# Sample attention with outputs on partitions and page loads split between SyncE and ScalarE, in a hybrid decoder layer

## Chip, cores and metric

One NeuronCore of a Trainium2 chip. The metric is the device time of one execution in microseconds (us); three executions of the kernel before were timed, and one more was profiled. Engines are named as in the profile: PE (TensorE), DVE (VectorE), ACT (ScalarE), POOL (GpSimd), SP (SyncE).

## What is computed

One layer of a hybrid decoder, run with the same weights for a prompt (1 x 256 tokens) and for 8 samples of 8 tokens each, which have 2048 cached positions in pages of 128. All is float32. Cut to what matters here:

```python
u = x @ w_in
# group A: convolution over time, width 31, per channel
y = conv_lin(glu(u)) ; A = silu(layer_norm(y))
# group B: attention with three branches
p_cmp = masked_softmax(q @ k_cmp - slope * dist)          # block means of the cache
score = where(forced, 1e4, sum_over_group(p_cmp))         # 16 of the 33 blocks of 64 are chosen
p_sel = masked_softmax(q @ k_sel - slope * dist, chosen)
p_win = masked_softmax(q @ k_win - slope * dist, window)
B = g0 * (p_cmp @ v_cmp) + g1 * (p_sel @ v_sel) + g2 * (p_win @ v_win)
# group C: retention (chunked), per-head norm, gate
h = layer_norm(alpha * x + concat(A, B, C) @ w_out)
y = layer_norm(alpha * h + moe(h) + gated_embedding)      # 4 of 32 experts
```

## The kernel before

The kernel is one program with the instructions of each engine written out by hand in order; engines meet through semaphores. PSUM's eight banks go round: `jobs()` (line 118) numbers every bank use, job n has bank n % 8, `open_bank` waits until the job eight before was freed, `full` and `freed` wait for a job's result and for its taking.

The stages in time: the projection of x (to 122 us), transposes to rows (to 130), attention of the samples (130 to 263), attention of the prompt (263 to 331), retention and the convolution's norm (331 to 376), `w_out`, norm and router (376 to 480), then the experts, whose weights (32 x 12 MB) stream from HBM through SP's queue (480 to 1460), and the last norm.

**Samples, in four pairs p = 0..3.** The 128 partitions of a pair are 2 samples x 2 key groups x 4 heads x 8 tokens. S is 128 x 2688: 512 window columns, 128 new ones, 2048 cached ones. For each pair:

1. PE makes the scores (`sample_scores`, line 601: six banks, each with two matmuls for the two samples, in the two column halves of the array) and those of the compressed blocks.
2. DVE adds distances and masks (`add_bias`, 1407), takes the maximum of the first 576 columns (1425), does the compressed branch (`compressed`, 1429), waits for the PE's `imp` job (importance, a matmul that sums over heads) and chooses blocks (`select`, 1444): the mask is added over 2048 columns (1457), the maximum is taken over 2112 (1458).
3. ACT takes exponents with sums (`exp_s`, 1122, line 1126). DVE turns each sum into a factor, gate / sum (`factor`, 1461), and ACT multiplies S by it (`scale_s`, 1129, line 1132).
4. PE transposes S in 21 blocks (`pt` jobs, line 640, all recorded at 542), and ACT and DVE copy them to PT in turns (lines 1145, 1480 to 1482).
5. PE makes the scores of the next pair, and then the output of this one (`sample_output`, 618): per sample 22 matmuls accumulate, the values (128 x 128) stationary and 64 columns of PT moving. The next pair's importance stands between the two samples' halves. DVE copies the output to mixT (1487 to 1494).

All matmuls are recorded at line 539, all transposes at 542; a float32 matmul gives two records.

**Loads.** The samples' cached pages (16 pages of 128 KB per sample, addresses from the page table) are loaded by POOL for samples 0 to 3 and by SP for 4 to 7 (`page_loader`, 396: four registers are loaded, then four DMAs are issued, four times). SP's order (lines 435 to 454): the pages of the compressed means for samples 0 to 7 (two buffers, freed by DVE's `cache_means`, 1358), then, when all eight means are done (`batch_means`), the pages of samples 4 and 5 into the same two buffers; when the output of pair 0 is full the windows of 4 and 5, the pages of 6 and 7; then later windows and weights, each behind the output of a pair. DVE's means of samples 6 and 7 (1472, 1476) stand between its steps for pair 0.

**POOL** does the convolution from 128 us on (lines 1998 to 2006: 240 multiplies and adds, one waiting for the other), and afterwards issues output DMAs (2007 to 2026).

**Prompt** (lines 729 to 736, 1543 to 1560): nine steps; each makes the scores of the next two heads, the output of the two before, and transposes. **Retention** (743 to 798): for three chunks attention matmuls `att`, outputs `ro`, states `rS`; then PE transposes the convolution's result (`cv`, line 779). Before the first of these PE waits for POOL's last convolution step (line 778). After the chunks `ri` (32 matmuls with the samples' states) and `rS_s`, then `ple` and the transposes `mx`.

Of the kernel before, what the change touches and what calls it, by code (L numbers as in the profile page):

```python
# [10 lines left out]
D, NPR, NB, TS = 1024, 256, 8, 8  # L11
# [106 lines left out]
def jobs():  # L118
# [5 lines left out]
    for p in range(4):  # L124
        out += [("pt", p, q) for q in range(6)]
# [5 lines left out]
    out += [("pcv",)] + [("pc", qi, g) for qi in range(2) for g in range(2)]  # L131
# [21 lines left out]
def build(nc, A, O):  # L153
# [11 lines left out]
    with ctx:  # L165
# [105 lines left out]
        S, Qbd, Vnew = su.take(2688), su.take(NB, 64), su.take(128)  # L271
# [59 lines left out]
        w_in_here, cmp_here, sel_here = many("w_in_here", 4), many("cmp_here", 2), many("sel_here", NB)  # L331
        batch_means = sem("batch_means")
# [7 lines left out]
        s_max, s_exp, s_fac, s_scaled = sem("s_max"), sem("s_exp"), sem("s_fac"), sem("s_scaled")  # L340
# [78 lines left out]
        def _(sp):  # L419
# [19 lines left out]
            sel_load(page_loads, 5)  # L439
# [4 lines left out]
            sel_load(page_loads, 7)  # L444
# [92 lines left out]
        def _(pe):  # L537
# [63 lines left out]
            def sample_scores(p):  # L601
                for c in range(6):
                    job = ("sw", p, c)
                    open_bank(pe, job)
                    for b2 in range(2):
                        b = 2 * p + b2
                        pe.wait_ge(sel_here[b], 16 * (NPG + 1))
# [25 lines left out]
            for p in range(4):  # L633
                for q in range(6):
                    job = ("pt", p, q)
                    open_bank(pe, job)
                    pe.wait_ge(s_scaled, 2 * p + (1 if q == 0 else 2))
# [16 lines left out]
                sample_output(p, 0)  # L654
# [11 lines left out]
            def prompt_scores(qi, hh):  # L666
                i, g = hh % 4, hh // 4
                gp = slice(g * 64, g * 64 + 64)
# [1489 lines left out]
```

## Time and profile before

| what | us |
|---|---|
| three executions | 1478.73, 1484.25, 1488.49 |
| median | 1484.25 |
| the profiled execution | 1493.66 |
| its span, first to last instruction | 1492.0 |
| PE busy in the span | 1365.1 (91%) |
| DVE / ACT / POOL busy | 522.2 / 225.2 / 248.8 |
| mean granted clock of TensorE | 0.927 of full |

The rows below come from the profiled execution; its times count from the span's start. A busy PE is not PE at its peak: matmuls are pipelined and their ends are modelled. Idle time of an engine that nothing waits for costs nothing.

### The profile page before, as it was taken

To read this page: it belongs to the slowest core of one execution; us is meant where nothing else is said; L and a number is where in the kernel's file an instruction comes from. 1 tells how busy PE (TensorE), PEld (TensorE's weight loads), DVE (VectorE), ACT (ScalarE), POOL (GpSimd) and SP (SyncE) were. 2 spreads that over 40 slices of the span, in tenths; PEclk is the share of its full clock that TensorE was granted. 3 is DMA by queue.
4 is the path that set the end of the run, shared out by engine and by line. 5 is a ranking of instruction groups with operands and counts; after the bars stand their busy time and mean duration, and the time that the engine had idled before them with its cause. 6 is when DMAs were issued, how large, how long until landed. Compare 5 with 4: busy or idle time off the path is not lost.

```text
span 1492.0 us, 20460 instructions
## 1 busy us (share of the span) xinstructions
PE 1365.1 (91%) x6319; PEld 594.3 (40%) x6320; DVE 522.2 (35%) x985; ACT 225.2 (15%) x384; POOL 248.8 (17%) x384
## 2 busy tenths in 40 slices
PE   5996588898998899999999999999999999999972
PEld 3674467564453333333333333333333333333320
DVE  0147753666484122223232231332123322232333
ACT  0012321440120100111011110101011101111102
POOL 5405989830030000000000000000000000000000
PEclk9998787566989999999999999999999999999986
DMA  9985372251454999999999999999999999999971
GB/s 351 370 290 161 107 246 120 114 151 55 166 201 194 417 415 418 418 411 413 417 409 404 403 416 408 401 394 417 405 411 381 418 418 404 368 417 419 417 306 37
DMA packets 118870, 488.00 MB, mean 327 GB/s; under 512 B 17586, under 2 KB 42755, under 8 KB 84947
## 3 DMA queue, kind: packets, MB, share of 16 engines
q1 hardware_dynamic: 102674, 449.33, 76.1%
q0 software_dynamic: 10160, 23.91, 4.8%
q10 hardware_dynamic: 5984, 14.11, 2.7%
q8 instruction: 28, 0.46, 0.1%
q14 instruction: 24, 0.19, 0.0%
HBM read 494.20 MB, written 9.47 MB: 338 GB/s over the span
## 4 chain that ended last, share of the span: by engine, by line
PE 82%; DVE 7%; DMA 4%; issue 2%; SPq 2%; ACT 1%; ACTq 1%; DVEq 0%; POOL 0%; POOLq 0%
PE psum L539 76%; PE psum L542 6%; DMA early<-in_w_down 2%; DMA arena<-in_w_in 1%; DMA arena<-in_w_up 1%; SPq L405 1%; ACTq L1095 1%; DVE arena L1361 1%; SPq L472 0%; DVE arena L1458 0%; DVE arena L1457 0%; DVE arena L1332 0%; DVE arena L1510 0%; ACT arena L1126 0%; DVE arena L1506 0%
## 5 line engine op out<-in xcount | busy, mean ns | idle before, releaser
L539 PE MATMUL psum<-arena 128*64 128x512 f32 (+11 forms) x2862 | 659.8, 536 | 42.1 <-DMA arena<-in_w_in 17.8
L539 PE MATMUL psum<-early,arena 128*64 128x512 f32 (+1 forms) x1928 | 456.0, 600 | 7.6 <-issue 6.1
L539 PEld LDWEIGHTS psum<-arena 128*64 128x64 f32 (+5 forms) x2862 | 286.4, 167 | 381.8 <-issue 323.9
L539 PEld LDWEIGHTS psum<-early,arena 128*64 128x64 f32 (+1 forms) x1928 | 148.0, 140 | 281.3 <-issue 275.7
L1916 DVE SCALAR_TENSOR_TENSOR arena<-psum,arena 128x1024 f32<-128x1024 f32 (+1 forms) x96 | 122.7, 1280 | 232.7 <-PE psum L539 232.7
L2043 POOL DMA_INDIRECT arena<-h_dram,arena x32 | 32.5, 1017 | 906.3 <-PE psum L542 840.1
L542 PE MATMUL psum<-arena 128*128 128x128 f32 (+4 forms) x797 | 121.0, 300 | 40.8 <-ACT arena L1132 32.1
L1902 DVE COPY arena<-arena 128x3 f32 (+1 forms) x32 | 5.4, 169 | 418.6 <-ACT y_part L1260 418.6
L542 PEld LDWEIGHTS psum<-arena 128*128 128x128 f32 (+4 forms) x797 | 94.7, 151 | 105.7 <-issue 92.5
L539 PE MATMUL psum<-y_part 64*128 64x512 f32 (+1 forms) x444 | 122.0, 639 | 11.7 <-DVE arena L1916 5.4
L2005 POOL TENSOR_SCALAR arena<-arena,conv_w 128x256 f32<-128x256 f32 (+1 forms) x120 | 86.2, 719 | 11.8
L1255 ACT ACTIVATE arena<-psum 128x1024 f32<-128x1024 f32 x27 | 27.6, 1024 | 364.2 <-PE psum L539 364.2
L539 PEld LDWEIGHTS psum<-y_part 64*128 64x128 f32 (+1 forms) x444 | 31.5, 170 | 98.1 <-issue 98.1
L1361 DVE TENSOR_REDUCE arena<-early 128x32 f32<-128x2048 f32 x16 | 35.8, 2279 | 94.8 <-DMA early<-in_pages 94.8
L2006 POOL TENSOR_TENSOR arena<-arena 128x256 f32<-128x256 f32 (+1 forms) x120 | 65.8, 548 | 10.0
L1260 ACT ACTIVATE y_part<-psum 128x512 f32<-128x512 f32 x37 | 21.6, 597 | 236.7 <-PE psum L539 236.7
L1869 DVE TENSOR_TENSOR arena<-psum,arena 128x512 f32<-128x512 f32 x37 | 25.6, 692 | 71.4 <-issue 45.2
L1332 DVE COPY arena<-psum 128x128 f32<-128x128 f32 (+5 forms) x62 | 26.3, 436 | 33.5 <-PE psum L542 18.1
L1276 ACT ACTIVATE arena<-arena 128x512 f32<-128x512 f32 x27 | 17.0, 631 | 112.3 <-DVE arena L1876 112.3
L1230 ACT ACTIVATE arena<-psum 128x1024 f32<-128x1024 f32 x32 | 32.7, 1022 | 7.1 <-PE psum L542 7.1
L1252 ACT ACTIVATE arena<-psum 128x2048 f32<-128x2048 f32 x5 | 9.4, 1877 | 134.2 <-PE psum L539 134.2
L1880 DVE SCALAR_TENSOR_TENSOR arena<-arena 128x512 f32<-128x512 f32 (+1 forms) x32 | 24.8, 776 | 3.6
(219 smaller groups left out, 564.9 us busy)
## 6 DMA issues: line engine op xcount, KB each, us to landing
early<-in_w_up SPq DMA_DIRECT2D x128, 1024.0 KB, 14.3
arena<-in_w_up SPq DMA_DIRECT2D x128, 1024.0 KB, 13.1
arena<-in_w_down SPq DMA_DIRECT2D x64, 1024.0 KB, 12.8
early<-in_w_down SPq DMA_DIRECT2D x64, 1024.0 KB, 13.9
early<-in_pages SPq DMA_DIRECT2D x160, 128.0 KB, 3.1
arena<-in_w_in ACTq DMA_DIRECT2D x23, 512.0 KB, 7.2
arena<-in_pages POOLq DMA_DIRECT2D x32, 128.0 KB, 6.8
early<-in_pages POOLq DMA_DIRECT2D x32, 128.0 KB, 6.6
```

What stands on the lines that cost most here:

```text
L539: return TE.matmul(out, lhsT, rhs, start=start, stop=stop, skip_group_check=True)
L542: return TE.transpose(out, in_, ident[0:in_.shape[0], 0:in_.shape[0]])
L1230: SE.activation(x_sb.rearrange("p (a k) n -> p a (k n)", a=2), psum[:, 6:8, :], ACT.Copy).then_inc(x_ready, 1)
L1255: SE.activation(hidden[:, 0].rearrange("p (b n) -> p b n", b=2), psum[:, 0:2, :], ACT.Copy).then_inc(hu_ready, 1)
L1332: last = VE.tensor_copy(dst, src)
L1361: last = VE.tensor_reduce(cm[:, b, kind].rearrange("p (a b) -> p a b", b=2), cmp_slot[:, b % 2, :, kind].rearrange("p a (b s) -> p a b s", ...
L1869: VE.tensor_tensor(gg[:, :, cols], turned[:, :, 0:HALF], bias[:, 0].unsqueeze(2).to_broadcast([128, 8, HALF]), ADD)
L1880: VE.scalar_tensor_tensor(out=u, in0=u, scalar=1.0, in1=g, op0=ADD, op1=MUL).then_inc(dve_loop, 6)
L1916: return VE.scalar_tensor_tensor(out=a, in0=psum[0:M, at:at + 2, :], scalar=gate_now[0:M, m], in1=a, op0=MUL, op1=ADD)
L2005: seen(GE.tensor_scalar(tmp, src(t), conv_w[:, k, t:t + 1], None, MUL))
L2006: seen(GE.tensor_tensor(dst, dst, tmp, ADD))
L2043: pool.indirect_dma_start(out=xg, out_offset=None, in_=h_dram, in_offset=bass.IndirectOffsetOnAxis(ap=listed[:, i:i + 1] if i else slots[: ...
```

## The change

- **Fused mask and maximum.** In `select` the mask's addition and the maximum over 2048 columns become one DVE instruction; the maximum of the 64 new columns is taken by a small reduce ahead of it.
- **Factors on outputs.** `scale_s` is gone: PE transposes the exponents as they are. `factor` keeps gate / sum in `fac_pair`, and DVE applies it to the outputs (`combine_output`: three instructions over 128 x 128).
- **Values move.** In `sample_output` PT (64 columns) is stationary and the values (128 columns) move; the two samples alternate and lie in the two column halves. Window, compressed and chosen branches have columns of their own; the new values have two buffers with zeros (two more memsets). The next importance comes after 14 of 23 pairs of matmuls. The output then lies with queries on partitions, so PE transposes it (`turn_output`), in the next pair behind the first `pt` job, and DVE copies that.
- **Pages.** The pages of samples 5 and 7 are issued by ACT, four at a time: eight after the copies of pair 0 (pair 1), four after the compressed exponents of pair 1 (2), four after the long exponents of pair 1 (2). SP keeps 4 and 6.
- **Alternation elsewhere.** In the prompt's scores and outputs and in `att`, `ro` and `ri` matmuls that lie in different halves of the array now alternate.

```diff
+        def four_pages(eng):
+            regs = [eng.alloc_register(f"four{n}") for n in range(4)]
+
+            def load(b, k, here):
+                at, dst = b * NPG + k * 4, sel_slot[b].rearrange("p a b c -> p (a b c)")
+                eng.load(regs, page_ids[0:1, at:at + 4])
+                for n, reg in enumerate(regs):
+                    page = eng.snap(reg, min_val=0, max_val=A["pages"].shape[0] - 1)
+                    eng.dma_start(dst[:, k * 1024 + n * 256:k * 1024 + n * 256 + 256],
+                                  A["pages"][bass.ds(page, 1), :, 256:512].rearrange("a p n -> (a p) n")).then_inc(here, 16)
+            return load
...
                 cmp_load(b)
             sp.wait_ge(batch_means, NB)
             sel_load(page_loads, 4)
-            sel_load(page_loads, 5)
             full(sp, ("o", 0))
             window_load(sp, 4)
             window_load(sp, 5)
             sel_load(page_loads, 6)
-            sel_load(page_loads, 7)
...
+                        pe.wait_ge(sel_here[b], 16 if b in (5, 7) else 16 * (NPG + 1))
+                        if b in (5, 7):
+                            pe.wait_ge(odd_here[b // 2 - 2], 16 * NPG)
...
-            def sample_output(p, b2):
-
-                job, cols, b = ("o", p), half[b2], 2 * p + b2
-                out = ps(job)[:, cols]
-                mm(out, vcr[0:32, b2], PT[0:32, 21, cols], True, False)
-                for t in range(21):
-                    v = (win[:, b % 4, 1, t * 128:t * 128 + 128] if t < 4 else
-                         Vnew if t == 4 else sel_slot[b][:, t - 5, 1])
-                    last = mm(out, v, PT[:, t, cols], False, t == 20)
+            def sample_output(p, values, at):
+
+                for n, (v, rows, t) in enumerate(values):
+                    for b2 in range(2):
+                        mm(ps(("o", p))[half[b2], at * 128:at * 128 + 128], PT[rows, t, half[b2]], v(b2), n == 0, n == len(values) - 1)
+
+            def part_of_output(p, values, begin, end):
+
+                for n in range(begin, end):
+                    v, rows, t = values[n]
+                    for b2 in range(2):
+                        last = mm(ps(("o", p))[half[b2], 128:256], PT[rows, t, half[b2]], v(b2), n == 0, n == len(values) - 1)
                 return last
...
+            def turn_output(p):
+                freed(pe, ("o", p))
+                open_bank(pe, ("oT", p))
+                close(turn(ps(("oT", p))[:, 0:128], o_rows), ("oT", p))
...
                         last = turn(ps(job)[0:32, 128:256], pgc)
                     close(last, job)
+                    if p and q == 0:
+                        turn_output(p - 1)
                 if p < 3:
                     sample_scores(p + 1)
                     sample_cmp(p + 1)
...
+                sample_output(p, window_values(p), 0)
+                sample_output(p, [(lambda b2: vcr[0:32, b2], slice(0, 32), 21)], 2)
+                chosen = chosen_values(p)
                 if p < 3:
+                    part_of_output(p, chosen, 0, 8)
                     sample_importance(p + 1)
-                close(sample_output(p, 1), ("o", p))
-                if p < 3:
+                    close(part_of_output(p, chosen, 8, 17), ("o", p))
                     sample_values(p + 1)
+                else:
+                    close(part_of_output(p, chosen, 0, 17), ("o", p))
+            turn_output(3)
...
+                for b2, t in enumerate((TSK, TWK)):
+                    for g in range(2):
+                        gp = slice(g * 64, g * 64 + 64)
+                        last = mm(ps(pair[g])[:, 256 * b2:256 * b2 + Kq], uT[gp, TQ + i, tokens], uT[gp, t, 0:Kq], True, True)
+                        if b2:
+                            close(last, pair[g])
...
+                out = [ps(job)[g * 64:g * 64 + 64, 0:128] for g in range(2)]
+                for g in range(2):
+                    mm(out[g], vcp[0:4, g * 64:g * 64 + 64], pcT[0:4, 8 * qi + i + 4 * g], True, False)
+                for b2 in range(2):
+                    for k in range(qi + 1):
+                        for g in range(2):
+                            last = mm(out[g], kvR[:, k, 3 + 2 * b2, g * 64:g * 64 + 64], PTp[:, (2 * n + g) % 4, b2 * (qi + 1) + k], False,
                                       b2 == 1 and k == qi)
...
+                open_bank(pe, ("ri", z))
+            for hp in range(2):
+                for b in range(NB):
+                    for z in range(2):
+                        job, hh = ("ri", z), 2 * hp + z
                         last = mm(ps(job)[0:64, hh * 64:hh * 64 + 64], q_wide[head(hh), hh // 2, b],
                                   s_in[head(hh), hh // 2, b], b == 0, b == NB - 1)
-                close(last, job)
+                        if hp and b == NB - 1:
+                            close(last, job)
...
+                freed(pe, ("oT", p))
...
-            def scale_s(p, n):
-                a, b = ((0, 576), (576, 2688))[n]
-                act.wait_ge(s_fac, 2 * p + n + 1)
-                SE.activation(S[:, a:b], S[:, a:b], ACT.Copy, scale=fac[:, n + 1:n + 2]).then_inc(s_scaled, 1)
-
...
-                scale_s(p, 0)
+                if p in (1, 2):
+                    pages_of(2 * p + 3, 2, odd_here[p - 1])
                 exp_s(p, 1)
-                scale_s(p, 1)
+                if p in (1, 2):
+                    pages_of(2 * p + 3, 3, odd_here[p - 1])
                 if p:
                     full(act, ("o", p - 1))
                 take(("vc", p), (vcr[0:32], ps(("vc", p))[0:32, 0:256].rearrange("p (a b) -> p a b", a=2)))
                 for q in (0, 2, 4):
                     take(("pt", p, q), (PT[:, 4 * q:4 * q + 4], ps(("pt", p, q)).rearrange("p (a b) -> p a b", a=4)))
+                if p == 0:
+                    act.wait_ge(batch_means, NB)
+                if p < 2:
+                    for k in range(2):
+                        pages_of(2 * p + 5, k, odd_here[p])
...
+            VE.memset(Vnew[64:128, 0], 0.0)
+            VE.memset(Vnew[0:64, 1], 0.0)
...
-                seen(VE.tensor_tensor(blocks, blocks, selb.unsqueeze(2).to_broadcast([128, 32, 64]), ADD))
-                seen(VE.tensor_reduce(mx[:, 2:3], S[:, 576:2688], AX, MAXOP))
-                VE.tensor_scalar(nmx[:, 2:3], mx[:, 2:3], -1.0, None, MUL).then_inc(s_max, 1)
+                seen(VE.tensor_reduce(mx[:, 2:3], S[:, 576:640], AX, MAXOP))
+                seen(VE.tensor_tensor_reduce(blocks, blocks, selb.unsqueeze(2).to_broadcast([128, 32, 64]), 1.0, mx[:, 2:3], ADD, MAXOP, mx[:, 3:4]))
+                VE.tensor_scalar(nmx[:, 2:3], mx[:, 3:4], -1.0, None, MUL).then_inc(s_max, 1)
...
-                VE.tensor_scalar(f, f, gs[:, p, 2 - n:3 - n], None, MUL).then_inc(s_fac, 1)
+                seen(VE.tensor_scalar(f, f, gs[:, p, 2 - n:3 - n], None, MUL))
+
+            def combine_output(p):
+                job = ("o", p)
+                full(dve, job)
+                seen(VE.tensor_scalar(o_rows, ps(job)[:, 0:128], fac_pair[:, p, 0:1], None, MUL))
+                seen(VE.scalar_tensor_tensor(out=o_rows, in0=ps(job)[:, 128:256], scalar=fac_pair[:, p, 1:2], in1=o_rows, op0=MUL, op1=ADD))
+                VE.tensor_tensor(o_rows, ps(job)[:, 256:384], o_rows, ADD).then_inc(bank_free[bank(job)], 1)
+
...
+            def take_output(p):
...
             for p in range(4):
-                factor(p, 1)
...
                     cache_means(7)
                 if p:
-                    full(dve, ("o", p - 1))
+                    take_output(p - 1)
...
                 take(("pt", p, 5), (PT[:, 20], b[:, 0:128]), (PT[0:32, 21], b[0:32, 128:256]))
+                factor(p, 1)
                 if p < 3:
...
+                combine_output(p)
+            take_output(3)
```

## Rows read from the trace of the kernel before

**Rows 1.** Windows: length, busy us (PE, PEld, DVE, ACT, POOL), clock, DMA share, GB/s.
```profile
245.00:263.00 18.00, 17.32 (x88) 17.05 (x89) 0.48 (x2) 0.36 (x1) 16.18 (x21) 0.58 0.00 1
...
520.00:1440.00 920.00, 915.75 (x4282) 310.43 (x4278) 248.82 (x337) 104.67 (x123) 27.71 (x28) 1.00 1.01 408
```

**Rows 2.** Chain of waits, 122 to 330 us: start, us, engine, line.
```profile
150.84 4.40 DVE arena L1361 x2
...
186.40 3.92 DMA arena<-in_windows
...
209.30 2.16 ACT arena L1126 x2
...
212.12 2.06 ACT arena L1132
214.32 3.50 PE psum L542 x18
...
231.35 2.30 DVE arena L1457
233.68 2.37 DVE arena L1458
...
245.68 17.70 PE psum L539 x88
```

**Rows 3.** Chain of waits, 300 to 490 us.
```profile
333.71 0.64 PE psum L542 x2
...
350.81 6.65 PE psum L539 x64
...
360.56 0.75 DVE early L1635
```

**Rows 4.** Timeline of POOL: start, us, line, operation, idle before.
```profile
229.55 0.92 POOL L2005 TENSOR_SCALAR arena<-arena,conv_w 128x256 f32<-128x256 f32 x1
...
231.38 3.06 POOL L2005 TENSOR_SCALAR arena<-arena,conv_w 128x256 f32<-128x256 f32 x1
...
304.01 0.32 POOL L2006 TENSOR_TENSOR arena<-arena 128x64 f32<-128x64 f32 x1
```

**Rows 5.** Timeline of DVE.
```profile
131.44 0.48 DVE L1391 MEMSET arena<- 128x512 f32 x1
...
220.06 0.69 DVE L1415 TENSOR_TENSOR arena<-psum,arena 128x512 f32<-128x512 f32 x1 [1.45 <-PE psum L539]
...
226.43 0.42 DVE L1442 TENSOR_SCALAR arena<-arena 128x32 f32<-128x32 f32 x1
229.10 0.19 DVE L1448 COPY arena<-psum 128x30 f32<-128x30 f32 x1 [2.25 <-PE psum L539]
...
285.75 0.28 DVE L1332 COPY arena<-psum 128x128 f32<-128x128 f32 x1
...
356.28 0.42 DVE L1589 TENSOR_TENSOR arena<-arena 64x256 f32<-64x256 f32 x1
```

**Rows 6.** Timeline of SP: the pages of samples 6 and 7.
```profile
188.15 25.46 SPq L405 DMA_DIRECT2D arena<-in_pages  x32
```

**Rows 7.** Timeline of ACT: exponents of pair 0, its slowest DMA issue.
```profile
19.36 1.81 ACTq L1088 DMA_DIRECT2D arena<-in_w_in  x1
...
150.88 2.06 ACT L1126 ACTIVATE arena<-arena 128x2112 f32<-128x2112 f32 x1 [7.48 <-DVE arena L1459]
```

**Rows 8.** DMA issues: count, KB each, median us to landing.
```profile
arena<-in_pages POOLq DMA_DIRECT2D x32, 128.0 KB, 6.8
...
arena<-in_pages SPq DMA_DIRECT2D x32, 128.0 KB, 2.1
```

**Rows 9.** Timeline of PE: two records are one matmul.
```profile
163.46 3.65 PE L539 MATMUL psum<-early,arena 128*64 128x512 f32 x16
...
198.71 3.74 PE L539 MATMUL psum<-arena,early 128*128 128x64 f32 x32
...
282.81 1.11 PE L539 MATMUL psum<-arena,y_part 128*64 128x128 f32 x4
```

More of the change, by code:

```diff
@@ L124, in jobs @@
     for p in range(4):
-        out += [("pt", p, q) for q in range(6)]
+        out += [("pt", p, 0)] + ([("oT", p - 1)] if p else []) + [("pt", p, q) for q in range(1, 6)]
         if p < 3:
@@ L130, in jobs @@
             out += [("imp", p + 1), ("vc", p + 1)]
-    out += [("pcv",)] + [("pc", qi, g) for qi in range(2) for g in range(2)]
+    out += [("oT", 3), ("pcv",)] + [("pc", qi, g) for qi in range(2) for g in range(2)]
     out += [("ps", 0, 0), ("ps", 0, 4)] + [("pct", qi, g) for qi in range(2) for g in range(2)]
@@ L745, in _ @@
                 for z in range(2):
-                    job = ("att", c, z)
-                    open_bank(pe, job)
-                    for hh in (z, z + 2):
-                        last = mm(ps(job)[0:M, hh * 128:hh * 128 + M], uT[head(hh), TRK + hh // 2, tok(c)],
-                                  uT[head(hh), TRQ + hh // 2, tok(c)], True, True)
-                    close(last, job)
+                    open_bank(pe, ("att", c, z))
+                for hh in range(RH):
+                    job = ("att", c, hh % 2)
+                    last = mm(ps(job)[0:M, hh * 128:hh * 128 + M], uT[head(hh), TRK + hh // 2, tok(c)],
+                              uT[head(hh), TRQ + hh // 2, tok(c)], True, True)
+                    if hh >= 2:
+                        close(last, job)
                 if c == 1:
@@ L758, in _ @@
                 for z in range(2):
-                    job = ("ro", c, z)
-                    open_bank(pe, job)
+                    open_bank(pe, ("ro", c, z))
                     freed(pe, ("att", c, z))
-                    for hh in (z, z + 2):
-                        out = ps(job)[0:M, hh * 64:hh * 64 + 64]
-                        last = mm(out, attT[0:M, hh, 0:M], rvR[0:M, c, hh * 64:hh * 64 + 64], True, c != 1)
-                        if c == 1:
-                            last = mm(out, q_dec[head(hh), hh // 2], S1[head(hh), hh // 2], False, True)
-                    close(last, job)
+                for hp in range(2):
+                    for z in range(2):
+                        hh = 2 * hp + z
+                        last = mm(ps(("ro", c, z))[0:M, hh * 64:hh * 64 + 64], attT[0:M, hh, 0:M], rvR[0:M, c, hh * 64:hh * 64 + 64], True, c != 1)
+                        if hp and c != 1:
+                            close(last, ("ro", c, z))
+                    if c == 1:
+                        for z in range(2):
+                            hh = 2 * hp + z
+                            last = mm(ps(("ro", c, z))[0:M, hh * 64:hh * 64 + 64], q_dec[head(hh), hh // 2], S1[head(hh), hh // 2], False, True)
+                            if hp:
+                                close(last, ("ro", c, z))
                 if c < 2:
@@ L785, in _ @@
             for z in range(2):
-                job = ("ri", z)
-                open_bank(pe, job)
-                for hh in (z, z + 2):
-                    for b in range(NB):
+                open_bank(pe, ("ri", z))
+            for hp in range(2):
+                for b in range(NB):
+                    for z in range(2):
+                        job, hh = ("ri", z), 2 * hp + z
                         last = mm(ps(job)[0:64, hh * 64:hh * 64 + 64], q_wide[head(hh), hh // 2, b],
                                   s_in[head(hh), hh // 2, b], b == 0, b == NB - 1)
-                close(last, job)
+                        if hp and b == NB - 1:
+                            close(last, job)
             for hp in range(2):
@@ L1486, in _ @@
                     select(p + 1)
-                src = ps(("o", p))[:, 0:128].rearrange("p (b g i t) -> p b g i t", b=2, g=2, i=4)
-                cols = slice(NPR + 16 * p, NPR + 16 * p + 16)
-                full(dve, ("o", p))
-                for g in range(2):
-                    gp = slice(g * 64, g * 64 + 64)
-                    last = VE.tensor_copy(mixT[gp, 2:6, cols].rearrange("p i (b t) -> p i b t", b=2),
-                                          src[gp, :, g].rearrange("p b i t -> p i b t"))
-                last.then_inc(bank_free[bank(("o", p))], 1)
+                combine_output(p)
+            take_output(3)
             def prompt_scores(n):
```

54 lines of the change are left out of this document (28 added, 26 removed).

## The prediction

> **What bounds the kernel now.** I read the windows first. From 520 to 1440 us the DMA engines are full (share 1.01, 408 GB/s) and PE is busy for 915.75 of 920 us [rows 1]: the experts' stream. The change touches nothing in it, so it can only start it earlier or later, and a gain ahead of it comes out one for one. The part that is changed lies between 130 and 361 us, and there I read the chain of waits. For one pair of samples it shows a ring with little overlap [rows 2]: the long exponents on ACT (2.16), a factor on DVE, the scaling on ACT (2.06), the transposes (3.50), the next scores, then DVE's mask (2.30) and maximum (2.37). Three more things end on it: DVE's means of samples 6 and 7 (4.40 each, the second behind the first), the landing of the windows of 4 and 5, which SP issues behind 32 pages, and the last pair's output (17.70). What the chain can't show is who stands just behind it. The timeline of POOL shows it: its convolution ends at 304.01 + 0.32 = 304.33 [rows 4], and PE first needs it at the transposes that begin at 333.71 [rows 3]. So the convolution has 29.4 us of slack there. That is the number that matters most.
>
> **The sum, step by step.** I follow the new order from one start of long exponents to the next; now they start at 150.88 [rows 7] and, for pairs 2 and 3, at 209.30 and 233.68 + 2.37 + 0.2 = 236.25 [rows 2].
>
> Memsets: 512 columns take 0.48 [rows 5], so two of 128 are 0.3 on DVE's path, no cover.
>
> Fused instruction: no row has it. Below, it takes one pass as the mask's addition does (2.30); above, the two passes that it replaces (4.67) [rows 2]; a loss has no ground, since above these two nothing is left to add. I take 2.33, as the row of the addition has the same operands, and 0.2 for the reduce over 64 columns. Mask and maximum go from 4.67 to 2.53: 2.1 per pair. Pair 0's exponents then start at 150.88 + 0.3 - 2.1 = 149.1.
>
> Pair 0 to 1: the scaling goes, but DVE's two means stand behind it, 2 x (4.40 + 0.2) = 9.2, to 158.3. Then DVE's copies (1.9, an estimate from 128x512 and smaller copies), the factor (0.6), and bias to compressed branch, 220.06 to 226.85 = 6.8 [rows 5]: 167.6. The importance follows at once (0.5): PE has then done 14 pairs of output matmuls, where now a whole sample stands before it (22 matmuls at 0.234 = 5.1 [rows 9]; in the shown pair DVE waits from 226.85 to 229.10 for it). The choice, 229.10 to 231.35 = 2.25 [rows 2, 5], and 2.7 for mask, maximum and sign: exponents of pair 1 at 173.1. ACT's eight pages after pair 0's copies start at 158.3 with the eighth mean and, at SP's 25.46 / 32 = 0.80 per page [rows 6], end at 164.7, before its first exponents are missed at about 165.6. The four after the compressed exponents lie in ACT's idle time before the long ones.
>
> Pair 1 to 2: exponents 2.16, then the transposes without factor and scaling. But four pages of sample 5 are issued behind those exponents: 4 x 0.80 = 3.2, and a landing of 2.1 (SP) to 6.8 (POOL) [rows 8], taken as 3, nearer to SP's row. The scores of pair 2 start at 173.1 + 2.2 + 6.2 = 181.5, where now they wait for the windows until 186.40 + 3.92 = 190.32 [rows 2]. SP's own 16 pages (158.3 + 12.8) and windows (+ 3.9) are there at 175. Queued behind the four pages on ACT are its copies of the transposes; they end near 182, before the output needs them. From scores to exponents: the first score 2.2 (217.82 to 220.06 [rows 2, 5]), 6.8, 0.5, 2.25, 2.7 = 14.5, so 196.0 (now 209.30). `combine_output`, three instructions at 0.28 [rows 5], lies beside the exponents, and `turn_output` costs one transpose, 0.2.
>
> Pair 2 to 3: the same with a landing of 4, because a 4 MB weight is issued just before: 2.2 + 3.2 + 4 + 14.5 = 23.9, so 219.9 (now 236.25). Pair 3 to its output: 2.2 + 3.6 + 0.2 + 0.8 = 6.8: 226.7.
>
> The last output: 44 matmuls took 17.70 at a granted clock of 0.58, that is mostly at 1.2 GHz [rows 1, 2]. Now 23 pairs with 128 moving columns. Lower end: pairs in the two column halves with 512 columns took 3.65 / 4 = 0.91 [rows 9], so 0.23 for 128: 5.3. Upper end: two such matmuls one after the other in one half took 1.11 [rows 9], so 0.55 each even for a pair: 12.7. I take 0.46, the lower one at the slower clock: 10.6. With combine and turn (1.2) that ends at 238.5, where now it ends at 263.38 [rows 2]: 24.9 gained, the bounds 22.8 and 30.2.
>
> Prompt: the matmuls of the two key groups alternate. A 1.11 for two in one half [rows 9] falls to 0.55 where they overlap; DVE's steps then bound most of the loop. I put 8 us, between 0 and 15. PE then comes to the transposes of the convolution at 238.5 + (333.71 - 263.38) - 8 = 300.8, and with all ends between about 288 and 311.
>
> **There POOL is late instead.** Its convolution has no step taken away, so it still ends at 304.33 [rows 4]. It is held while DVE masks: the operation beside the mask at 231.35 took 3.06 instead of 0.92 [rows 2, 4], and the fused instruction has the same operands. So the transposes start at about 304.5 instead of 333.71: 29.2 gained, however far below 304.5 the attention gets.
>
> Behind it: `ri` (6.65) halves to 3.3 by alternation, and DVE's norm until 356.70 [rows 5] takes its place: the update of the states ends 2.5 earlier than 360.56 + 0.75 [rows 3]. Below it is 0, above 3.3. The other alternations are below 0.5 and count nothing.
>
> Sum: 29.2 + 2.5 = 31.7. The profiled execution takes 1493.66 (span 1492.0 and 1.7 around it), so 1462.0 in its terms; it is 9.4 above the median of 1484.25, which gives 1452.6 for the median.
>
> The Trainium skill speaks against the split of the pages: "DMA: Bandwidth & Descriptors", section "Issuing engines are not separate DMA queues", says that issuing from several engines saves only the sequencer's time, usually small beside the transfer. By that, sample 5 would come no sooner, the scores of pair 2 would start near 188, PE would arrive at 307 and the time would be 1455. The trace does not bear it out: 0.80 of issue per page, while 128 KB at 408 GB/s are 0.32 [rows 1, 6]. "SBUF — State Buffer", "SBUF: two separate sides", says that a DVE instruction with two SBUF inputs locks GpSimd out for its whole length; by it the fused one holds POOL as before, and longer if it is longer.
>
> **Rivals.**
> - *The fused instruction takes both passes*, 4.67. For: a reduction beside a full output is unseen here. Against: one pass reads all it needs. POOL is held for 2.35 longer four times: 304.33 + 9.4 = 313.7; PE comes at 310. Gain 20.0 + 2.5: 1461.8.
> - *The fused instruction doesn't hold POOL.* Each hold now costs up to 3.06 - 0.92 = 2.14 [rows 4], four of them 8.6: the convolution ends at 295.8 and the attention is last, 300.8. Gain 32.9 + 2.5: 1448.9. Against: same operands.
> - *Pages are dear on ACT.* At its slowest issue, 1.81 [rows 7], a page costs 1.0 more: eight behind the exponents (8), each of the two eights takes 14.5 and overflows its gap (158.3 to 165.6 for the first, about 6.5 for the second: 7 + 8), the other fours theirs by 1 each: 25. PE comes at 326; gain 7.7 + 2.5: 1474.
> - *Slower.* The same place, with issues that wait for ACT's own queue: from 0.80 to X per page the path grows by 32X - 33, and beyond 2.15 us per page it passes what the change gives (333.71 + 2.5). At 2.75 it grows by 55, to 356: 20 lost, 1504. For: no row shows ACT issuing with addresses from registers. Against: SP does just that in 0.80.
>
> **How the numbers follow.** POOL last: 0.62. Two passes: 0.13. POOL free: 0.12. Dear pages: 0.06. Slower: 0.04. Pages no sooner: 0.03. One per cent, 15 us, is about what a measurement of this kernel tells from no change. Faster by more holds for all but the dear pages and the slower case: 0.90; within 1%: 0.06; slower: 0.04. The range goes from 1442 (POOL free with a quicker attention, or the spread of 5 us around the forecast) to 1466 (two passes and the same spread); the dear pages and beyond are left out.
>
> **What would show it.** In the new profile: PE waiting some us for POOL ahead of the transposes of the convolution, which start near 304; one DVE instruction of 2.3 per pair over 2048 columns, and POOL operations of 2 to 3 us beside it; exponents of pairs 1 to 3 near 173, 196 and 220; ACT's DMA issues at 0.6 to 0.9 each; an output of the last pair of about 10 us; the stream of the experts starting some 32 us earlier at an unchanged rate. It is wrong if the transposes of the convolution start after 308, if PE doesn't wait for POOL, or if the stream gives the time back.

## The result and the profile after

The kernel after takes 1464.94 us (median of ten timed runs, 1463.45 to 1466.97), the kernel before 1487.54 in ten runs beside it (1475.82 to 1492.64): a ratio of 0.9862, 95% interval 0.9835 to 0.9889. The forecast was 1452.6 with a range of 1442 to 1466: faster by over 1%, as expected, but by 22.6 us and not by 31.7 (three of these ten runs of the kernel before are the three whose median, 1484.25, the forecast started from). The profiled execution takes 1465.64 (span 1464.0), 28.0 less than that of before.

First PE, in the timeline of the kernel after (start, us, engine, line, operation, count, and idle time before with its releaser): the scores of pair 3, the last pair's output, the end of `ro` ahead of the convolution's transposes, these, and `ri`.

```profile
208.62 4.08 PE L551 MATMUL psum<-arena 128*64 128x512 f32 x14 [7.11 <-DMA arena<-in_pages]
...
230.96 5.54 PE L551 MATMUL psum<-arena 128*64 128x128 f32 x92 [0.73 <-DVE arena L1380]
...
298.85 2.56 PE L551 MATMUL psum<-arena 128*128 128x64 f32 x16 [0.93 <-DVE arena L1635]
305.01 0.69 PE L554 MATMUL psum<-arena 128*128 128x128 f32 x2 [3.59 <-POOL arena L2066]
...
321.08 3.57 PE L551 MATMUL psum<-early 64*64 64x64 f32 x61
```

The fourth line answers to 333.71 in [rows 3]: 28.7 earlier, and PE, done at 298.85 + 2.56 = 301.41, waits 3.59 for POOL, for which it did not wait before. The second line answers to the 17.70 of [rows 2], which ran at a granted clock of 0.56 where this ran at 1.00; the last answers to the 6.65 of [rows 3], and there the granted clock is 0.50 in both, so the halving is not the clock's. The timeline of POOL has the wait's other end, the last operation of the convolution, 0.6 later than in [rows 4], and the operation that stands beside the fused instruction of pair 0, which is held for 2.35, as one beside the mask was for 3.06 [rows 4]:

```profile
146.96 2.35 POOL L2066 TENSOR_TENSOR arena<-arena 128x256 f32<-128x256 f32 x1
...
304.63 0.32 POOL L2066 TENSOR_TENSOR arena<-arena 128x64 f32<-128x64 f32 x1
```

DVE's groups by line from 140 to 232 us (busy us, mean ns of one, idle before) have the fused instruction and the small reduction, where [rows 2] has 2.30 and 2.37:

```profile
L1508 DVE CUSTOM_DVE_ANT_1 arena<-arena 128x2048 f32<-128x2048 f32 x4 | 9.4, 2352 | 0.1
...
L1507 DVE TENSOR_REDUCE arena<-arena 128x1 f32<-128x64 f32 x4 | 0.9, 220 | 0.1
```

ACT's timeline has the four long exponents and its page issues between them, eight in 4.41, that is 0.55 each (SP took 0.80 [rows 6], and 0.72 for the 16 pages of sample 6 in this kernel):

```profile
148.96 2.06 ACT L1171 ACTIVATE arena<-arena 128x2112 f32<-128x2112 f32 x1 [6.27 <-DVE arena L1509]
159.26 4.41 ACTq L420 DMA_DIRECT2D early<-in_pages  x8
...
172.93 2.06 ACT L1171 ACTIVATE arena<-arena 128x2112 f32<-128x2112 f32 x1 [6.33 <-DVE arena L1509]
...
194.62 2.06 ACT L1171 ACTIVATE arena<-arena 128x2112 f32<-128x2112 f32 x1 [6.36 <-DVE arena L1509]
195.11 1.40 ACTq L420 DMA_DIRECT2D arena<-in_pages  x3
196.68 0.35 ACTq L420 DMA_DIRECT2D arena<-in_pages  x1
224.37 2.06 ACT L1171 ACTIVATE arena<-arena 128x2112 f32<-128x2112 f32 x1 [6.74 <-DVE arena L1509]
```

Behind the transposes, SP's queue gives four marks, since each of these transfers is issued when a stage ends (the update of the states, the transposes of the mixed rows, the first norm, the embedding gate). After:

```profile
329.05 0.40 SPq L471 DMA_DIRECT2D arena<-in_x_rows  x1
...
344.00 0.36 SPq L489 DMA_DIRECT2D arena<-in_ln  x1
...
382.94 4.39 SPq L505 DMA_DIRECT2D h_dram<-arena  x3
...
439.42 0.67 SPq L510 DMA_DIRECT2D early<-in_ln  x1
```

and before:

```profile
361.33 0.40 SPq L459 DMA_DIRECT2D arena<-in_x_rows  x1
...
375.20 0.36 SPq L477 DMA_DIRECT2D arena<-in_ln  x1
...
413.20 4.18 SPq L493 DMA_DIRECT2D h_dram<-arena  x3
...
468.25 0.68 SPq L498 DMA_DIRECT2D early<-in_ln  x1
```

The lead over before is 32.3, 31.2, 30.3, 28.8 at the four marks and 28.0 at the end: 3.6 are gained between the transposes and the first mark, and 4.3 are lost again behind it, a little in each stage. How much of that the change itself causes is taken up below.

### The profile page after: what moved, and what is told of

Its sections match the earlier page's. It is cut to its first block, busy times and chain, and to the rows that moved or that the text cites. A ratio compares the mean times of both kernels' runs of the same rounds, so it can differ in the third digit from the quotient of the medians.

```text
span 1464.0 us, 20510 instructions
## 1 busy us (share of the span) xinstructions
PE 1322.6 (90%) x6339; PEld 552.6 (38%) x6340; DVE 519.1 (35%) x1003; ACT 214.2 (15%) x376; POOL 248.2 (17%) x384
## 4 chain that ended last, share of the span: by engine, by line
PE 70%; POOL 11%; SPq 6%; DMA 5%; issue 4%; DVE 2%; ACT 1%; DVEq 0%; ACTq 0%; POOLq 0%
PE psum L551 65%; POOL arena L2065 6%; PE psum L554 5%; POOL arena L2066 5%; SPq L407 4%; DMA out_win_s<-y_part 2%; DMA early<-in_w_down 2%; DMA early<-in_pages 1%; DVE arena L1409 1%; DMA arena<-in_w_in 0%; SPq L404 0%; SPq L484 0%; DVE arena L1976 0%; POOL out_win_s L2081 0%; SPq L405 0%
## 5 line engine op out<-in xcount | busy, mean ns | idle before, releaser
L551 PE MATMUL psum<-arena 128*64 128x512 f32 (+9 forms) x2878 | 634.1, 531 | 56.5 <-DMA arena<-in_w_in 18.0
L551 PE MATMUL psum<-early,arena 128*64 128x512 f32 (+2 forms) x2056 | 462.2, 578 | 11.6 <-issue 8.7
L551 PEld LDWEIGHTS psum<-arena 128*64 128x64 f32 (+2 forms) x2878 | 262.2, 158 | 396.4 <-issue 345.5
L551 PEld LDWEIGHTS psum<-early,arena 128*64 128x64 f32 (+1 forms) x2056 | 154.5, 140 | 283.8 <-issue 276.2
L554 PE MATMUL psum<-arena 128*128 128x128 f32 (+5 forms) x801 | 122.8, 300 | 36.7 <-ACT arena L1171 9.6
L554 PEld LDWEIGHTS psum<-arena 128*128 128x128 f32 (+5 forms) x801 | 94.1, 150 | 104.5 <-issue 77.6
L1308 ACT ACTIVATE y_part<-psum 128x512 f32<-128x512 f32 x37 | 21.6, 597 | 236.4 <-PE psum L551 236.4
## 6 DMA issues: line engine op xcount, KB each, us to landing
arena<-in_w_down SPq DMA_DIRECT2D x64, 1024.0 KB, 13.3
```

The lines of the kernel that those rows point to most:

```text
L551: return TE.matmul(out, lhsT, rhs, start=start, stop=stop, skip_group_check=True)
L554: return TE.transpose(out, in_, ident[0:in_.shape[0], 0:in_.shape[0]])
```

## Experiments

Theory: POOL's convolution has taken the place of PE's path, 3.6 us ahead of it, so what lies ahead of 305 on PE's path is free, and the kernel before lost time there in some executions that the kernel after can't gain. Rivals: POOL's end isn't what ends the wait; the parts of the change are worth little in themselves; the time comes or goes in the experts' stream. All runs in one table, in us: when PE was done with what stands ahead of the transposes, when POOL's convolution ended, when the transposes began (all from the profile), and the median of the timed runs. The runs were made in groups, and the kernel before, run beside each, had medians from 1487.5 to 1490.2, so that differences of a few tenths between rows say nothing.

| kernel | PE | POOL | transposes | time (runs) |
|---|---|---|---|---|
| before | 333.6 | 304.3 | 333.6 | 1487.5 (10) |
| before_look | 317.7 | 304.0 | 317.7 | 1475.5 (1) |
| before_conv_two | 316.1 | 270.5 | 316.1 | 1485.0 (10) |
| after | 301.4 | 305.0 | 305.0 | 1464.9 (10) |
| after_look | 299.9 | 304.6 | 304.6 | 1465.4 (4) |
| after_plg_late | 288.7 | 304.7 | 304.8 | 1465.2 (4) |
| after_unfused | 308.1 | 303.1 | 308.1 | 1465.1 (4) |
| after_pages_sp | 311.5 | 304.6 | 311.5 | 1466.2 (4) |
| after_short_conv | 303.9 | 214.1 | 303.9 | 1462.6 (4) |
| after_conv_two | 299.2 | 270.7 | 299.2 | 1458.4 (4) |
| after_two_late | 290.3 | 270.6 | 290.3 | 1450.2 (6) |
| two_late_unfused | 295.9 | 270.2 | 295.9 | 1455.9 (4) |
| two_late_pages_sp | 305.8 | 271.2 | 305.8 | 1462.5 (4) |
| two_late_fours | 291.1 | 271.4 | 291.1 | 1451.3 (6) |

**What varies in the kernel before.** Both kernels profiled once more, without an edit.

> The kernel before, profiled once more. Its profiled execution took 1493.66 us, above all its timed runs (1476 to 1493), while the timed runs of the kernel after lie within 3.5 us. Theory: what varies in the kernel before lies in the stretch from 130 to 331 us, where PE's own path sets the time and which the kernel after hides behind POOL's convolution. Then this profile's span differs from 1492.0 by what differs ahead of the transposes of the convolution (333.71), above all in the last pair's output (17.70) and the prompt's loop, and from those transposes to the end it takes 1158.3 within 1 us. Rival: the variation lies in the stretch behind the transposes or in the experts' stream; then 1158.3 changes by as much as the span.

This execution took 1475.51 (span 1473.9), 18.1 less than the profiled one of before. The windows of both over the same work, the last pair's output and the prompt's loop (length, busy us of PE, PEld, DVE, ACT, POOL, then the granted clock, the DMA share, GB/s), first the execution that the prediction read:

```profile
245.68:263.38 17.70, 17.70 (x89) 17.21 (x89) 0.00 (x0) 0.00 (x0) 15.97 (x20) 0.56 0.00 1
263.38:333.60 70.22, 60.64 (x313) 43.49 (x312) 44.83 (x151) 33.97 (x106) 44.16 (x92) 0.60 0.41 134
```

then before_look:

```profile
246.55:256.97 10.42, 10.42 (x89) 10.09 (x89) 0.00 (x0) 0.00 (x0) 9.33 (x13) 1.00 0.01 2
256.97:317.70 60.73, 49.36 (x314) 35.06 (x312) 45.35 (x151) 33.96 (x106) 49.73 (x98) 0.75 0.35 102
```

and from its PE timeline the last output and the transposes:

```profile
246.55 10.42 PE L539 MATMUL psum<-arena 32*128 32x64 f32 x88 [0.73 <-DVE arena L1332]
...
317.74 0.44 PE L542 MATMUL psum<-arena 128*128 128x128 f32 x2
```

The same 44 matmuls (88 records) take 10.42 at a granted clock of 1.00, the level of 2.4 GHz, and 17.70 at 0.56, mostly at 1.2 GHz. In both, PE had waited 6.4 for ACT, transposed and waited 0.73 for DVE just before; before_conv_two below has 10.42 too. So of the step from 17.70 to the 5.54 of the kernel after, 7.3 are the clock's, and at a granted clock of 1.00 the change takes 10.42 to 5.54. The prompt's loop is 9.5 shorter (256.97 to 317.74 against 263.38 to 333.64), at 0.75 instead of 0.60. So 15.9 of the 18.1 lie ahead of the transposes, as the theory has it, but behind them it takes 2.2 less too, more than the 1 expected. POOL ended at 304.0, so in this execution its slack is 13.7 and not 29.4.

> The kernel after once more, as the mark for the runs beside it: 1465 us, between 1463 and 1467, with the transposes of the convolution at 305.0 within 0.5, since POOL's chain sets them. If PE's own path set the time, they would move from execution to execution by some us, as the time of the kernel before does.

1465.41, and the transposes at 304.64: PE came 1.5 earlier than in the other profile and POOL 0.4, and PE's wait for POOL is 1.1 longer.

**Who is last.** The weight that SP issues ahead of the late tables goes behind `w_out`:

```diff
-            sp.dma_start(w_plg, A["w_plg"]).then_inc(plg_in, 16)
             full(sp, ("o", 2))
...
             sp.dma_start(w_out, A["w_out"]).then_inc(wout_in, 16)
+            sp.dma_start(w_plg, A["w_plg"]).then_inc(plg_in, 16)
```

> The kernel after with the 4 MB weight of the embedding gate issued by SP behind w_out (near 237) instead of ahead of the late tables (193.05). Sample 7's last four pages, which ACT issued at 195.11 to 197.03 and which landed at 208.6, should then land 3 to 4 us after their issue, at 200.5: 8 us less on PE's path, which comes to the transposes of the convolution at 293.5. Theory: POOL holds them all the same, to 305, and the time stays at 1465 (1463.5 to 1466.5). Rival 1: PE's path sets the time in spite of the waits shown: 1457. Rival 2: the pages are late for another reason than the big load: the scores of pair 3 still start near 208.

```profile
197.67 6.40 PE L551 MATMUL psum<-arena 128*64 128x512 f32 x56
...
287.27 1.46 PE L551 MATMUL psum<-arena 128*128 128x64 f32 x16 [0.93 <-DVE arena L1635]
304.78 0.69 PE L554 MATMUL psum<-arena 128*128 128x128 f32 x2 [16.05 <-POOL arena L2066]
```

In this PE timeline the scores of pair 3 (first line) wait for no page any more, PE is done 12.7 earlier, and nearly all of it becomes wait for POOL: 1465.15. So the big load made the pages late, and PE's path was not the bound.

Then POOL's convolution shorter, first by leaving taps out:

```diff
-                    for t in range(1, CK):
+                    for t in range(1, CK // 2):
```

> The kernel after with 14 of the 30 taps left in each part of POOL's convolution (convolution results are not the reference's). Its end falls from 304.95 to about 212. Theory, POOL is last by 3.6 us: the transposes of the convolution start when PE comes, at 301.4, and the output rows that POOL issues behind the convolution have landed long before (0.8): 1464.9 - 3.6 - 0.8 = 1460.5, between 1458 and 1462; and the runs spread by more than 3.5 us, because PE's own path sets the time again. Rival 1, POOL isn't what ends the wait: 1465. Rival 2, POOL's operations hold DVE's in the prompt's loop: without them PE comes before 297 and the time is below 1456.

1462.59, outside the 1458 to 1462 expected, as PE came at 303.9 instead of 301.4; the four runs spread by 5.2, as expected. The chain of waits from 205 to 260 us has one long piece:

```profile
218.92 30.00 DMA early<-in_late
```

and the DMA issues of the same stretch (count, KB, median us to landing) name its cause:

```profile
out_win_s<-in_cache_win POOLq DMA_DIRECT2D x1, 4032.0 KB, 31.6
early<-in_late SPq DMA_DIRECT2D x1, 1220.0 KB, 30.0
```

POOL, done at 214, issues its 4 MB copy of the windows at 216.8, just ahead of SP's late tables, which land after 30.0 us instead of 5.2 in the kernel after; the prompt's masks wait for them, 13.28. From the transposes behind these masks to the convolution's, PE then takes 49.8 with no POOL operations beside it, at a granted clock of 0.83, where the kernel after takes 55.6 at 0.62. Rival 2 is not decided by that: after_plg_late, with POOL beside it, takes 53.2. A convolution that is shortened less avoids this. Each multiplication gets a second operation:

```diff
-                        seen(GE.tensor_scalar(tmp, src(t), conv_w[:, k, t:t + 1], None, MUL))
+                        seen(GE.tensor_scalar(tmp, src(t), conv_w[:, k, t:t + 1], 0.0, MUL, ADD))
```

POOL's groups by form from 126 to 306 us (busy us, mean ns of one, idle before), in the kernel after:

```profile
L2065 POOL TENSOR_SCALAR arena<-arena,conv_w 128x256 f32<-128x256 f32 x60 | 55.5, 924 | 5.9
...
L2065 POOL TENSOR_SCALAR arena<-arena,conv_w 128x64 f32<-128x64 f32 x60 | 28.8, 480 | 5.9
```

and in after_conv_two:

```profile
L2065 POOL TENSOR_SCALAR arena<-arena,conv_w 128x256 f32<-128x256 f32 x60 | 30.7, 512 | 5.9
...
L2065 POOL TENSOR_SCALAR arena<-arena,conv_w 128x64 f32<-128x64 f32 x60 | 19.1, 319 | 5.9
```

> The kernel after, whose convolution multiplies each tap with two operations in one instruction (times the weight, plus 0.0) instead of one, all computed as before. On POOL the first tap, which has two, takes 0.55 over 128x256 where the others, with one, take 0.92, and 0.39 against 0.48 over 128x64. If that is the number of operations: 60 x 0.37 + 60 x 0.09 = 28 us less, the convolution ends near 277, in the middle of the prompt's loop and not beside the loads ahead of it. Theory, POOL was last by 3.6 us and its output rows by 0.8 more: the transposes of the convolution start when PE comes (301.4, in the unfused kernel 308) and the time is 1465.4 - 4.4 = 1461, between 1458 and 1463. Rival 1: the first tap is short for another reason (no wait ahead of it, its place in memory), the convolution stays as long and the time at 1465. Rival 2: the earlier end sets off POOL's copy of the windows beside something else and PE comes later, as with the shortened convolution: 1463 to 1465.

The convolution ends 34 earlier, at 270.7, PE comes to the transposes at 299.2 and waits for nothing: 1458.43, 7.0 less than after_look, where 4.4 were expected. In the two profiles the transposes are 5.5 earlier, since PE itself came 0.8 earlier, and the spans differ by 4.7; where the rest of the 7.0 between the medians lies is not shown.

> Both: the convolution's multiplications with two operations each, and the 4 MB weight behind w_out. If POOL's end (305) and PE's arrival (301.4) are two paths of nearly one length, each edit alone gives 0 to 4 us, and both together what is left on the longer of the two: PE at 293.5 and POOL at 277 make 11.5 us and the output rows' 0.8: 1465.4 - 12.3 = 1453, between 1450 and 1456. If one of the two does nothing: 1461 or 1465.

1450.15, 15.3 less than after_look (12.3 expected), where the first edit alone gives 7.0 and the second 0.3, which is within the spread of its runs. The two paths are one behind the other, and what either edit is worth depends on the other. The control, the same convolution in the kernel before:

> Control: the kernel before with the two-operation convolution alone. POOL's end falls from 304 to about 277, and PE comes to the transposes between 317 and 334, so it waits for POOL in neither: no change within the spread of the kernel before, ratio 0.99 to 1.01, and its profile shows no wait for POOL. Rival, a shorter convolution helps by itself (less held beside it): ratio below 0.99.

Ratio 0.9992 (0.9965 to 1.0018): 34 us off POOL's chain show no gain there, and PE, at 316.1, doesn't wait for POOL. The interval would still hide 5 us.

**What the parts of the change are worth.** Mask and maximum as two instructions again, in the kernel after and in after_two_late:

```diff
-                seen(VE.tensor_tensor_reduce(blocks, blocks, selb.unsqueeze(2).to_broadcast([128, 32, 64]), 1.0, mx[:, 2:3], ADD, MAXOP, mx[:, 3:4]))
+                seen(VE.tensor_tensor(blocks, blocks, selb.unsqueeze(2).to_broadcast([128, 32, 64]), ADD))
+                seen(VE.tensor_reduce(mx[:, 2:3], S[:, 576:2688], AX, MAXOP))
```

> The kernel after with the mask's addition (2.30) and the maximum (2.37) as two instructions again, all else kept. They take 4.67 + 0.2 where the fused one and the small reduction take 2.35 + 0.3: 2.2 more per pair on the ring, 8.7 for four pairs. Theory, a gain that POOL hides in part: PE comes to the transposes at 301.4 + 8.7 = 310.1, POOL still ends at 305 (only the addition holds it, as the fused one does), so 5.1 are lost: 1470, between 1468 and 1472. Rival 1, the ring has slack at its page transfers (PE waits 1.5 and 7.1 us for them) and the pages don't shift with it: up to 8.6 of it is hidden and the time stays at 1465 to 1466. Rival 2, both instructions hold POOL: its convolution ends near 314 and the time is 1474.

> The version with the two-operation convolution and the late 4 MB weight (1450.2), with mask and maximum as two instructions again. What the fused instruction is worth where POOL hides nothing and no page transfer is waited for: 2.2 per pair, 8.7 for four: 1459, between 1456 and 1461. Rival, it is worth little in itself, as its undoing cost nothing in the kernel after: 1450 to 1452.

In the kernel after nothing is lost, 1465.06; the 1470 expected missed, and the time is that of Rival 1. Its mechanism holds in part. The scores of pair 3 wait 4.4 instead of 7.1 for their pages, and the last long exponents start 4.2 later (228.59 instead of 224.37), not 8.7. The last output then takes 7.31 instead of 5.54, and PE comes to the transposes 6.7 later. POOL hides 3.6 of this; the other 3.1 are gone by the end of the profile; why, no run tells.

In after_two_late 5.8 are lost (four runs from 1450.50 to 1459.05, so this is rough), and the transposes start 5.6 later. Of the 8.7 of the instructions alone (DVE's groups there still have 2.35 and 2.35), 7.5 reach the last long exponents, 220.63 instead of 213.17. So this ring passes nearly all of it on; 1.6 come back at the last output, which takes 5.54 at a granted clock of 1.00 instead of 7.13 at 0.76.

The pages of samples 5 and 7 by SP again (ACT's `pages_of` calls gone, `sel_load` of 5 and 7 back on SP, as in the kernel before):

> The kernel after with all pages of samples 5 and 7 issued by SP again, all else kept. Theory, the split is worth some us on PE's path, and POOL hides them: SP's 16 more pages at 0.72 push its windows of 4 and 5 from 171 to 182 and their landing to 188, so the scores of pair 2 start at 188 instead of 181.5; those of pair 3 wait for the windows of 6 and 7 until 212 instead of for ACT's pages until 208.6; PE comes to the transposes at 304 to 306 instead of 301.4, POOL at 305, and the time is 1465 to 1467. Rival, the split is what made the attention shorter: pair 3 starts later than 220, PE comes after 313 and the time is above 1470.

> The same version with the pages of samples 5 and 7 issued by SP again. With POOL last, the split was worth 0.8 us. Theory, POOL hid the rest: the scores of pair 2 start at 188 instead of 180.1 and those of pair 3 near 214 instead of 199.6, when SP's windows of 6 and 7 have landed; 14.5 more on PE's path: 1465, between 1460 and 1468. Rival, issuing from a second engine saves only the sequencer's time and the pages come no sooner: 1450 to 1452.

With POOL last the split is worth 0.8, within the spread of the runs; without POOL last it is worth 12.3 (1462.45). In two_late_pages_sp, PE's scores of pairs 2 and 3 wait for the windows, which SP issues behind its pages:

```profile
188.54 3.32 PE L553 MATMUL psum<-arena 128*64 128x512 f32 x9 [10.09 <-DMA arena<-in_windows]
...
216.25 4.12 PE L553 MATMUL psum<-arena 128*64 128x512 f32 x14 [5.79 <-DMA arena<-in_windows]
```

where after_two_late starts them at 180.1 and 199.5. SP's timelines have the issue of these windows, in two_late_pages_sp:

```profile
184.11 0.83 SPq L429 DMA_DIRECT2D arena<-in_windows  x2
...
212.41 0.83 SPq L429 DMA_DIRECT2D arena<-in_windows  x2
```

and in after_two_late:

```profile
170.81 0.83 SPq L429 DMA_DIRECT2D arena<-in_windows  x2
...
190.80 0.84 SPq L429 DMA_DIRECT2D arena<-in_windows  x2
```

The order of the queue is what the split buys: what SP issues behind its pages comes 13.3 and 21.6 earlier. This decides against the last rival of the prediction, by which the pages come no sooner: SP alone is still issuing pages for pair 2 at 183.9, where with the split all of them have landed by 180.1.

No run undoes the factors on the outputs, the moving values or the alternation by itself, so what each of these is worth is not shown.

**A further step.** ACT's last fours ahead of the exponents (in after_two_late):

```diff
                     pages_of(2 * p + 3, 2, odd_here[p - 1])
+                    pages_of(2 * p + 3, 3, odd_here[p - 1])
                 exp_s(p, 1)
-                if p in (1, 2):
-                    pages_of(2 * p + 3, 3, odd_here[p - 1])
```

> The version with both edits, and ACT's last four pages of samples 5 and 7 issued ahead of its long exponents instead of behind their start. ACT waits 6.7 us there for DVE, after four pages of 1.9; four more fit. The scores of pair 2 waited for those pages until 180.1; they then start when the transposes are done, near 178.6: 1.5 less: 1448.7, between 1447 and 1450.5. Rival, the fours delay the exponents or the pages land no sooner: 1450 to 1452.

1451.34 where 1448.7 was expected, and inside the rival's 1450 to 1452. The exponents of pairs 2 and 3 do start 1.0 and 0.6 earlier, but the last pair's transposes then take 4.07 instead of 3.37 (granted clock 0.50 and 0.61), its output 7.45 instead of 7.13 (0.72 and 0.76), and PE comes 0.8 later to the transposes of the convolution, so nothing of it arrives; the ranges of the runs overlap, so a difference from after_two_late isn't shown. Best of all is after_two_late: 1450.15 (1446.93 to 1451.16), 0.9737 of the kernel before (0.9707 to 0.9766).

## Why the prediction was right and wrong

*The step that failed* is the last one: "it is 9.4 above the median of 1484.25, which gives 1452.6 for the median". The forecast lets POOL set the start of the transposes, and the 9.4 was, as far as the profiles show, mostly time that PE lost ahead of them in the one execution that was read: of the 18.1 between it and before_look, 15.9 lie there. (No execution near the median was profiled, and beside the median of ten runs, 1487.54, the term would have been 6.1.) A time set by POOL doesn't shrink with PE's: in before_look PE came 15.9 earlier and POOL 0.3. With POOL's end, 304.5, plus what follows in the profile, the step before had the answer for every execution, 1462.0, within 5. The mistake stands already at "that is the number that matters most": 29.4 of slack in one execution, 13.7 in another. What the change can gain is that slack, so the gain is large where the kernel before is slow, and the kernel after varies by 3.5 us where the kernel before varies by 17. Of the 12.3 between forecast and median this step is 9.4. The other 2.9 (3.6 in the profiled execution) are what was lost behind the transposes, 4.3, and POOL's end, 0.5 later, less 1.1 that the update of the states gained beyond the forecast.

*The sum in the profiled execution's own time* held: 1462.0 against 1465.64. Point by point:

- Starts of the long exponents: 149.1, 173.1, 196.0, 219.9 expected, 148.96, 172.93, 194.62, 224.37 found. The last is off by the landing taken as 4 "because a 4 MB weight is issued just before": the pages, issued until 197.03, had landed at 208.62, after 11.6. The mechanism was right, as after_plg_late shows, and its size three times too small.
- The fused instruction: 2.33 and 0.2 expected, 2.35 and 0.22 found; it holds POOL as before. The rivals of two passes and of a free POOL fall.
- The last output: 10.6 expected, 5.54 found, near the lower bound of 5.3, at a granted clock of 1.00. The bounds held; the clock that was assumed did not (in the other profiles with the change this output takes up to 7.45).
- Pages on ACT: 0.80 expected, 0.55 found. The rival of dear pages and the slower one fall.
- PE's arrival: 300.8 expected, 301.4 found, by errors that cancel: 4.5 more at the exponents, 5.1 less at the output, 0.9 more in the prompt (a gain of 7.1, not 8).
- POOL last: 304.5 expected, 304.95 found, with 3.59 of wait. This was the main claim, and after_plg_late (16.05 of wait, same time) and after_conv_two (no wait, 7.0 less) show it.
- Behind it: 2.5 gained by `ri` expected, 3.6 found at the first mark, then 4.3 lost, which no step had: 1.1, 0.9 and 1.4 in the three stages between the marks and 0.8 in the stream. The losses of the first two stages recur. The stages take 13.9 and 37.9 to 38.0 in the three profiles without the change, 14.1 to 15.4 and 38.5 to 39.9 in all eleven with it.
  - First stage: PE waits 3.5 to 4.9 for DVE ahead of its 12 last transposes (0 to 0.8 without the change), and these then take 1.7 to 2.6 without their own waits: 2.56 at a granted clock of 0.50 in after_two_late, 1.45 at 1.00 in the kernel before. In the profiled execution of after there is also a wait of 0.8 for ACT, which waits for output rows that POOL now issues behind its convolution; but after_two_late has no such wait, and there the stage takes 15.0 all the same.
  - Second stage: the granted clock is 1.00 in the three profiles without the change and 0.94 to 0.98 with it.
  - The rest, 1.4 and 0.8, is no more than profiles of one kernel differ by: the third stage takes 55.1 to 55.9 without the change and 55.1 to 56.6 with it, at a granted clock of 0.88 in both before and after, and the stream 1021.3 to 1023.8 and 1021.4 to 1025.6.

*Open.* The time from the transposes to the end differs from profile to profile, 1154.8 to 1160.1, and a good part of it is the experts' stream (1021.3 to 1025.6 behind the last mark). It was at its shortest in after_pages_sp, two_late_pages_sp and after_unfused. So the 6.5 by which the transposes of after_pages_sp start later than those of after are 2.3 at the end of the two profiles, and 0.8 between medians whose runs overlap. No run tells why. Nor does any run tell why the clock is granted in one execution of the kernel before and not in another, or why it is lower behind the first mark in the kernel after.

## What to carry to other kernels

Before a profiled gain is turned into a median, ask which engine sets the time afterwards: the difference between the profiled execution and the median belongs to the engine that lost it, and goes if another one is last. Profile the kernel before more than once where its runs are wide, and read the slack of the next engine in each. An edit that is worth nothing alone may be worth 8 beside another, so two paths of nearly one length are best cut together.

## What the runs showed of the hardware

A multiplication on POOL took 924 ns over 128x256 with one operation and 480 to 513 with two (times the weight, plus 0.0), and 480 against 319 to 356 over 128x64. The added operation makes it shorter, and the convolution lost 34 us of 176 by it; why, no run tells. ACT issued a page whose address comes from a register in 0.55 to 0.62 where eight stand together (0.4 to 0.8 in the fours), SP in 0.72 to 0.82. SP's issues stand in a loop and ACT's are written out one by one, so the difference need not be the engine's. The Trainium skill ("DMA: Bandwidth & Descriptors", "Issuing engines are not separate DMA queues") says that issuing from several engines saves only the sequencer's time, usually small beside the transfer. What was saved here is such time, but it was not small: SP issued the windows 13.3 and 21.6 us earlier, and two sequencers instead of one were worth 12.3 us once nothing hid them.
